# A mixture-of-experts block and an attention block in one kernel: one early weight load fewer, the context product and its load moved, and two mask additions moved to GpSimd

**Profile.** The page is one execution under the profiler, slowest core; times in us unless marked ns, Lnnn a source line. Parts: engine busy times, 40 slices in busy tenths (PEclk is TensorE's granted clock), DMA queues, the critical chain, the costliest instruction groups (busy, mean ns, idle before and its releaser), DMA issues. The chain is left out here.

```text
span 802.4 us, 14122 instructions
## 1 busy us (share of the span) xinstructions
PE 749.4 (93%) x5753; PEld 544.6 (68%) x5753; DVE 441.5 (55%) x772; ACT 322.1 (40%) x554; POOL 39.4 (5%) x31
## 2 busy tenths in 40 slices
PE   8999999899999999886787899999989999999998
PEld 5979976564646655653644687665648888888886
DVE  3899755644631332132130698648286866677565
ACT  4566433411432342241240755667442443343431
POOL 1000021000000000000000033200000000000000
PEclk9999999999999999999998999999999999999999
DMA  8894449988989999999999996600016444665301
GB/s 297 290 349 158 158 180 401 337 318 338 409 334 419 408 421 417 411 421 418 414 417 407 403 242 225 209 2 1 2 58 256 158 158 165 219 222 181 105 1 52
DMA packets 106451, 208.24 MB, mean 260 GB/s; under 512 B 7925, under 2 KB 55318, under 8 KB 98590
## 3 DMA queue, kind: packets, MB, share of 16 engines
q1 hardware_dynamic: 105470, 205.26, 68.6%
q10 hardware_dynamic: 864, 2.18, 0.7%
q0 software_dynamic: 64, 0.05, 0.0%
HBM read 206.38 MB, written 1.08 MB: 259 GB/s over the span
## 5 line engine op out<-in xcount | busy, mean ns | idle before, releaser
L2663 DVE TENSOR_TENSOR unit_parts<-ring,unit_parts 128x2048 fp32r<-128x2048 f32 x33 | 75.5, 2289 | 57.8 <-ACT unit_parts L1975 57.8
L1975 ACT ACTIVATE unit_parts<-ring 128x2048 fp32r<-128x2048 f32 x33 | 62.9, 1912 | 73.9 <-PE psa L1337 43.0
L1039 PE MATMUL psv<-ring,arena 128*32 128x256 f32 x960 | 62.3, 417 | 14.9 <-DMA ring<-in_w_up_dram 13.7
L1336 PE MATMUL psv<-column_parts,unit_parts 128*128 128x512 f32 (+1 forms) x192 | 65.5, 389 | 1.6 <-DVE arena L2745 1.4
L1336 PE MATMUL psa<-column_parts,unit_parts 128*128 128x512 f32 (+1 forms) x192 | 65.1, 387 | 0.0
L1039 PEld LDWEIGHTS psv<-ring,arena 128*32 128x32 f32 x960 | 35.5, 120 | 37.2 <-issue 23.5
L1337 PE MATMUL psv<-column_parts,unit_parts 128*128 128x256 f32 (+1 forms) x192 | 52.0, 271 | 0.0
L1337 PE MATMUL psa<-column_parts,unit_parts 128*128 128x256 f32 (+1 forms) x192 | 52.0, 271 | 0.0
L2788 POOL TENSOR_TENSOR small<-small,consts 128x2 f32<-128x2 f32 (+4 forms) x15 | 28.2, 1884 | 457.4 <-DVE small L2499 240.9
L1788 ACT ACTIVATE arena<-psv 128x256 f32<-128x256 f32 x8 | 3.1, 384 | 101.4 <-PE psv L1039 101.4
L1336 PEld LDWEIGHTS psv<-column_parts,unit_parts 128*128 128x128 f32 x192 | 36.1, 188 | 9.3 <-DVE unit_parts L2663 1.5
(11 more groups left out here) (442 smaller groups left out, 1692.7 us busy)
## 6 DMA issues: line engine op xcount, KB each, us to landing
ring<-in_w_gate_dram SPq DMA_DIRECT2D x43, 1024.0 KB, 9.4
ring<-in_w_up_dram SPq DMA_DIRECT2D x39, 1024.0 KB, 5.2
arena<-in_w_down_dram SPq DMA_DIRECT2D x32, 1024.0 KB
ring<-in_w_mod_dram SPq DMA_DIRECT2D x24, 1024.0 KB, 7.8
ring<-in_w_in_dram SPq DMA_DIRECT2D x23, 1024.0 KB, 9.6
ring<-in_w_down_dram SPq DMA_DIRECT2D x11, 1024.0 KB, 7.3
ring<-in_w_out_dram SPq DMA_DIRECT2D x8, 1024.0 KB, 8.9
arena<-in_w_in_dram SPq DMA_DIRECT2D x8, 512.0 KB, 16.8
```

Of the source, the lines that this page charges most:

```text
L1039: mm = pe.matmul(mG[32 * e:32 * e + 32, f0:f0 + FF], XT[:, k, 32 * e:32 * e + 32], w, start=(k == 0), stop=(k == KD - 1))
L1336: pe.matmul(both_parts(bank, t_0, t_1), hi, col_parts[:, :, k, t_0:t_1], start=(k == 0), stop=False)
L1975: act.activation(unit_parts[q % 3][:, 0, :], slot_of(NPRE + u_), ACT.Copy).then_inc(upper_done, 1)
L2663: vec.tensor_tensor(lo, slot_of(NPRE + at["mlp"] + 3 * n + kind), hi, ALU.subtract).then_inc(lower_done, 1)
```

**Timings so far.**

| what | value |
|---|---|
| median of 3 runs | 804.11 us (802.36 to 804.24) |
| the profiled execution | 804.24 us, its span 802.4 us |
| TensorE matmul busy | 749.4 us (93%) |
| VectorE busy | 441.5 us (55%) |
| ScalarE busy | 322.1 us (40%) |
| GpSimd busy | 39.4 us (5%), six 128x512 multiplies among it, mean 1287 ns |
| DMA | 208.24 MB, mean 260 GB/s |

**Reference program.**

```python
# first block: mixture of experts, 4 groups of 8 experts, D = 1024, F = 256
for grp in range(N_GROUPS):
    hid = (jax.nn.silu(jnp.einsum('td,edf->tef', h, w_gate[grp]))
           * jnp.einsum('td,edf->tef', h, w_up[grp])) * combine[:, grp, :, None]
    y = y + jnp.einsum('tef,efd->td', hid, w_down[grp])
...
# second block: keys and values of a fixed context, and an attention with bias and mask
hc = _modulate(_rms_norm(ctx, norm1_g[l]), csh1, csc1)
q_ac, k_ac, v_ac, q_bc, k_bc, v_bc = _in_proj(hc, w_in[l])
...
bias = jnp.transpose(rpb[:, jnp.asarray(dr), jnp.asarray(dc)], (1, 0, 2, 3)).astype(jnp.float32)
s_loc = jnp.einsum('bnqhd,bnjhd->bnhqj', qb, kg).astype(jnp.float32) * scale + bias
s_loc = jnp.where(jnp.asarray(mask)[:, None], s_loc, -jnp.inf)
```

**Modification.** Unit 4 of the first pass no longer has a spare place: it is loaded into its ring place, and the second pass's unit 4 is loaded later, in the loop. The order of the loads for units 4 to 7 changes with it. The context weights of a pass are loaded ahead of unit 3 instead of unit 4, and `ctx_b` is computed ahead of the gate half instead of between the halves. The two mask additions go from VectorE to GpSimd, behind its last power for the head norms; the semaphore of the bias rows is one for both blocks of rows.

```diff
-        first_places = {4: (xjunk[:].rearrange("p a b -> p (a b)"), ar(24480, 1024)), 5: (ar(14848, 1024), ar(15872, 1024)), 6: (ar(20004, 1024), ar(21028, 1024)),
+        first_places = {5: (ar(14848, 1024), ar(15872, 1024)), 6: (ar(20004, 1024), ar(21028, 1024)),
                         7: (ar(13312, 1024), ar(25636, 1024))}
...
                     turn_weights(t)
                     pe.wait_ge(moe_tokens_copied, 2 * t + 1)
+                    pe.wait_ge(ctx_landed, 16 * t)
+                    ctx_b(mXT[0])
                     pe.wait_ge(moe_hidden_done, t)
                 for up_half in range(2):
-                    if up_half == 1 and not first:
-                        pe.wait_ge(ctx_landed, 16 * t)
-                        ctx_b(mXT[0])
...
             load_first_place(sp, 5)
-            sp.wait_ge(v_ready, at["mod", MOD_LAST - 1])
+            ring_place_free(4)
+            load_expert_unit(sp, 4, 0)
+            sp.wait_ge(logits_ready, 1)
+            load_first_place(sp, 6)
+            sp.wait_ge(a_ready, at["context turned"])
             sp.wait_ge(s_pad2, 16)
-            load_first_place(sp, 4)
+            load_first_place(sp, 7)
             for n in first_places:
                 ring_place_free(n)
                 load_expert_unit(sp, n, EPG)
-            sp.wait_ge(logits_ready, 1)
-            load_first_place(sp, 6)
-            sp.wait_ge(a_ready, at["context turned"])
-            load_first_place(sp, 7)
...
             for n in range(MU):
-                if n == EPG:
+                if n == 3:
                     sp.dma_start(cw, ctx_columns(CTX_C0 + CTX_W)).then_inc(ctx_landed, 16)
                 if n not in first_places:
                     expert_slot_free(n, 1)
                     load_expert_unit(sp, n, EPG)
...
                     load_expert_unit(sp, n, e0)
-                    if n == EPG:
+                    if n == 3:
                         sp.dma_start(cw, ctx_columns(c0)).then_inc(ctx_landed, 16)
...
-            def mask_bias(b):
-                mask = c("columns")[:, b * T:(b + 1) * T].unsqueeze(1).broadcast_to((P, BH, T))
-                dve.wait_ge(s_bias_rows[b], 64)
-                vec.tensor_tensor(bias[b], bias[b], mask, ALU.add).then_inc(bias_done, 1)
...
             head_sums("qa", [by_heads(sq_rows[:, b, :], 8) for b in range(NB)])
-            mask_bias(0)
...
             head_scale("qb", [pB[:, b, 0:512] for b in range(NB)])
-            mask_bias(1)
...
# GpSimd, behind the powers of the head norms
             for b in range(NB):
+                mask = c("columns")[:, b * T:(b + 1) * T].unsqueeze(1).broadcast_to((P, BH, T))
+                pool.wait_ge(s_bias_rows, 64 * (b + 1))
+                pl.tensor_tensor(bias[b], bias[b], mask, ALU.add).then_inc(bias_done, 1)
+            for b in range(NB):
                 power(rs5[:, 2 * b:2 * b + 2])
```

More of the change, by code:

```diff
@@ L282, in two_blocks @@
         s_ctx, s_fin_bc, s_ffn_bc, s_out = map(sem, ("s_ctx", "s_fin_bc", "s_ffn_bc", "s_out"))
-        s_pad0, s_pad1, s_pad2, bias_done = map(sem, ("s_pad0", "s_pad1", "s_pad2", "bias_done"))
-        s_bias_rows = [sem(f"s_bias_rows{b}") for b in range(NB)]
+        s_pad0, s_pad1, s_pad2, s_bias_rows, bias_done = map(sem, ("s_pad0", "s_pad1", "s_pad2", "s_bias_rows", "bias_done"))
         v_ready, v_free, a_ready, a_free = map(sem, ("v_ready", "v_free", "a_ready", "a_free"))
@@ L1513, in bias_rows @@
                         heads = bias[b][p0:p0 + GRID].rearrange("p (m v) t -> p v m t", v=2)[:, odd]
-                        sp.dma_start(heads, src).then_inc(s_bias_rows[b], 16)
+                        sp.dma_start(heads, src).then_inc(s_bias_rows, 16)
             for n, (ncols, src) in enumerate(post):
```

**Effect.** Change in run time: +1.3%.

The changed kernel takes 814.28 us (median, 813.48 to 814.84), the kernel before 803.44 us beside it (802.36 to 804.24): a ratio of 1.0133, 95% interval 1.0117 to 1.0148, so 10.8 us slower. Differences in us further down are worked out from such ratios, which can lie a microsecond or two from the difference of the two medians printed beside them.

The account below looks back on a forecast made before the run. The prediction took the expert stage as bound by weight traffic, not arithmetic. It summed 804.1 + 2.5 (unit sent later) + 1.0 (later gate half) - 0.3 (mask additions) = 807.3 us, range 804.3 to 810.5 us.

Parts of the forecast that it names:

- the move of the two mask additions to GpSimd: Ahead of attention: takes 2.29 us each off VectorE, but ScalarE is busy until 515 us, so a gain of 0 to 0.4 us.
- one 1 MB unit sent later: Expert stage: one unit fewer issued before 226 us and sent when the queue is full, plus 2.5 us at some 415 GB/s.
- the gate half that ends later in the second pass: Expert stage: gate half ends at about 251.3 instead of 247.4 us, next gate loads wait for it; allowed plus 1 us.
- holds one unit more, so most of this is covered: Load queue in the second pass: the extra unit covers most of the later gate half's delay, leaving plus 1 us.
- the path: Late expert stage: TensorE waits on up-projection units, so whatever lands later there ends the stage later, and everything behind it.
- the sum of 3.5 us: Expert stage: plus 2.5 us for the unit sent later and plus 1.0 us for the later gate half.
- GpSimd's speed: Mask additions on GpSimd: an estimated 5.1 us each, from 1287 ns for a 128x512 multiply, ending near 520 us.
- The strongest way to the other side: Slack between passes absorbs the shifted unit, freed VectorE time starts attention 2.3 us earlier: about 802 us; chance of faster 0.07.

**Why the prediction was wrong.**

**The main cause was missed.** The prediction gave the move of the two mask additions to GpSimd a gain of 0 to 0.4 us. It cost about 7 of the 10.8 us. With the two additions alone moved, the kernel took 812.51 against 803.77 us (6.8 us by the ratio of the runs); with them left on VectorE and everything else changed, 807.47 us. The step that failed was to weigh only two things, the time that VectorE saves and the moment when the bias is needed, and not what VectorE does while GpSimd adds. VectorE starts the scaling of the queries 0.07 us behind GpSimd's first addition. Each of those two multiplications reads both inputs from SBUF, and the pair took 8.51 us instead of 1.29 us. The two additions took 8.04 us together. One multiplication lasted 4.30 us where it takes 0.69 us elsewhere, and ended 0.55 us behind the end of the addition beside it: VectorE waits for whole instructions, it does not run slower. With the additions put off until the scaling is done, 1.46 us later, the pair was back at 1.29 us and the kernel took 805.6 us beside 803.77 us, a difference that its interval (-0.2 to 2.5 us) does not tell from zero. So the engine and the amount of work were not the cost, the overlap was.

The Trainium skill, SBUF — State Buffer, section "SBUF: two separate sides", calls the pair of ports that VectorE and GpSimd share an exclusive lock, "not a bandwidth split", held for the whole instruction, and counts a VectorE instruction with two SBUF inputs among those that need it against a GpSimd instruction that reads SBUF. By that rule, the trace agrees: 8.51 us beside 8.04 us of additions, and nothing lost, with the additions put off, by VectorE instructions that have an input in PSUM (0.30 and 0.69 us, as before).

**The lost time grew behind the wait.** TensorE sat idle 5.10 us for the scaled queries. Two overlapping windows of the changed kernel behind the wait (busy us of the engines, then the granted clock):

```profile
518.00:524.00 6.00, 3.12 (x10) 2.10 (x10) 5.05 (x7) 1.81 (x3) 2.27 (x1) 0.61 0.79 298
520.00:526.00 6.00, 5.12 (x14) 2.61 (x14) 3.05 (x7) 2.72 (x6) 0.27 (x1) 0.50 0.46 164
```

The granted clock is 0.50 from 520 to 526 us, the lower of TensorE's two levels (1.2 GHz), where the kernel before has 1.00; eight transposes took 1.97 us instead of 1.09 us. The first maximum of the scores came 7.95 us later than before, 5.0 us without the 3.0 us of the expert stage; at the end of attention the lag was 10.4 us, so 2.5 us more were lost between, where this stretch at the lower clock lies.

**The expert stage was right as a sum and wrong in its parts, which is luck in part.** The prediction had 2.5 us for one 1 MB unit sent later and 1.0 us for the gate half that ends later in the second pass. Together, with the masks left on VectorE, they measured 3.2 us (807.47 against 803.77 us), and the changed kernel's trace has the stage end 3.0 us later. The terms are not shown to add. With the context product and its load alone moved, the kernel took 806.26 against 803.77 us (2.1 us by the ratio), and the DMA engines fell to 289 GB/s from 250 to 260 us. With unit 4's early load alone taken away, the new order of the loads with it, the kernel took 808.1 against 803.59 us (3.9 us, with 1.7 to 6.1 as the interval), and they did not fall there. The prediction had seen that the queue "holds one unit more, so most of this is covered", and that holds: both together have 387 GB/s there.

The step that failed in this part is the path. The prediction let the stage end later by as much as the last loads land later, and left out that the work behind them can change its speed. The last up half did start 5.5 us later, but it took 2.7 us less (3.66 for 6.36 us), which gave back half. The clock did that. The windows of that up half, in the kernel before and in the changed one:

```profile
429.68:436.04 6.36, 6.35 (x64) 3.17 (x64) 0.00 (x0) 0.00 (x0) 0.00 (x0) 0.57 1.05 410
435.17:438.83 3.66, 3.66 (x64) 2.36 (x64) 0.00 (x0) 0.00 (x0) 0.00 (x0) 1.00 1.05 409
```

The same 64 matmuls ran at a granted clock of 0.57 in the kernel before and of 1.00 in the changed one. In the three traces with the old loads this half took 6.30 to 6.42 us, in the four with changed loads 3.66 us; why the clock was low there in the one order and not in the other is not shown. At equal speed the stage would have ended about 5.7 us later, by an estimate from the 3.0 and the 2.7 us, and the sum of 3.5 us would have been short. Why the start slipped by 5.5 us is not settled either: the windows show about 3.6 us of lost traffic up to there (405 against 399 GB/s on the mean from 182 to 430 us).

**GpSimd's speed was misjudged too, without effect.** From 1287 ns for a 128x512 multiplication the prediction took 5.1 us for each 128x2048 addition; with nothing holding them up they took 3.8 us.

**The strongest way to the other side**, slack that absorbs the unit and an attention that starts 2.3 us earlier on the freed VectorE, did not come. The expert stage ended 3.0 us later. With the masks on GpSimd behind the scaling, VectorE stood idle for 2.15 us until the first scores arrived, so its freed time could not start attention earlier.

**What to carry to other kernels.**

Before moving elementwise work to GpSimd, lay its time over VectorE's timeline and look for VectorE instructions with both inputs in SBUF: each one that starts beside it may wait for the whole GpSimd instruction, and the cost is what hangs on that VectorE result. If the work must be there, place it with one wait beside VectorE work that reads PSUM. In a stage bound by a load queue, ask where the queue runs dry; two changes that each open a gap may cost little more than one. And before a later landing is priced in full, look at the granted clock of the work behind it in both traces.

**What was not expected of the hardware.**

GpSimd is held up by VectorE as well as VectorE by GpSimd, and the kernel before already showed it. There GpSimd's power over 128x16 values took 4.88 us where it started beside VectorE's mask addition, and 2.90 us in the changed kernel, where that addition was gone:

```profile
485.56 2.29 DVE L2557 TENSOR_TENSOR arena<-arena,consts 128x2048 f32<-128x2048 f32 x1
485.73 4.88 POOL L2788 TENSOR_TENSOR small<-small,consts 128x16 f32<-128x16 f32 x1 [10.68 <-DVE small L2524]
```

The difference, 1.98 us, is close to what was left of VectorE's instruction (2.12 us). An operation of one form whose duration is 2.90 us in one place and 4.88 us in another is the sign to look for.
